# A hybrid encoder layer on one core: order of requests in the column stage, order of staging in the scan

## What was changed

In the column stage SyncE waits for and requests the slice of `w_ada` ahead of the wait for a column's SiLU and its store. The ring for z has six slots instead of three, and ScalarE's SiLU of a tile of z and the store of it come two places later (the load keeps its place). In the scan VectorE stages the statistics of chunk c+2 during chunk c, between the two decay products of chunk c+1, and not at the head of chunk c those of chunk c+1. VectorE reads a tile of its own (`sy`), which it fills at the head of each chunk; that copy is a link of its own chain. SyncE requests `w_out` (4 MB) behind the loads of the first two chunks' sums instead of at the start of the phase.

```diff
-    OUT, ZS, Z_FIRST = 3, 3, 4
+    OUT, ZS, Z_FIRST, Z_LAG = 3, 6, 4, 3
...
                     n = place(m, c)
+                    i = n - ADA_FIRST
+                    if 0 <= i < ADA_SLOTS - ADA:
+                        sp.wait_ge(ada_used, i + 1)
+                        load_ada(i + ADA)
                     sp.wait_ge(conv_silu, n + 1)
                     base = CONV_BASE[0] if m == 0 else CONV_BASE[1] + (RUNS[m][0] - NT0) * P
                     sp.dma_start(conv_rows[:, c, base - 2:base - 2 + outputs(m)], out[:, n % OUT, 0:outputs(m)]).then_inc(stored[n % OUT], 16)
-                    i = n - ADA_FIRST - 1
-                    if 0 <= i < ADA_SLOTS - ADA:
-                        sp.wait_ge(ada_used, i + 1)
-                        load_ada(i + ADA)
                     j = n - Z_FIRST
...
-                    j = n - Z_FIRST - 2
+                    j = n - Z_FIRST - Z_LAG - 1
...
-                    j = place(m, c) - Z_FIRST - 1
+                    j = place(m, c) - Z_FIRST - Z_LAG
...
+        sy = sb("chunk_stats_for_y", [P, 2, 6, N2])
...
-            sp.dma_start(S["w_out_raw"][:, :, :], I["w_out"].rearrange("l (k p) n -> p (l k) n", p=P)).then_inc(S["w_out_loaded"], 16)
...
                 sp.dma_start(rows[0:4, p, :].bitcast(F32), R["acs"][bass.ds(c, 1)].rearrange("o d a n -> (o d a) n")).then_inc(rows_in[p], 16)
+                if isinstance(c, int) and c == 1:
+                    sp.dma_start(S["w_out_raw"][:, :, :], I["w_out"].rearrange("l (k p) n -> p (l k) n", p=P)).then_inc(S["w_out_loaded"], 16)
...
-            LINKS = 3
+            LINKS = 4
...
+            def stage_y(c, p):
+
+                loop.link(nc.vector.tensor_scalar(sy[:, p], stats[:, bass.ds(c, 1), :, :].rearrange("p o k h -> p (o k) h"), 1.0, None, ALU.mult))
...
-                    cd = sm[r, p, CD, ...
+                    cd = sy[r, p, CD, ...
...
-                ea = sm[:, p, EA, 0:H] ...
+                ea = sy[:, p, EA, 0:H] ...
...
             stage(0, 0)
+            stage(1, 1)
...
                 loop.at(c * LINKS)
-                if more:
-                    stage(c + 1, 1 - p)
+                stage_y(c, p)
                 carry_on(c, p)
                 if more:
                     weights(c + 1, 1 - p, 0)
+                    if not (isinstance(c, int) and c == NT - 2):
+                        stage(c + 2, p)
                     weights(c + 1, 1 - p, 1)
                 add_up(c, p)
```

More of the change, by code:

```diff
@@ L1457, in carry_on @@
                     r, cols = slice(g * SSM_N, (g + 1) * SSM_N), slice(g * GW, (g + 1) * GW)
-                    cd = sm[r, p, CD, g * HG:(g + 1) * HG].rearrange("p (h o) -> p h o", o=1).to_broadcast([SSM_N, HG, SSM_N])
+                    cd = sy[r, p, CD, g * HG:(g + 1) * HG].rearrange("p (h o) -> p h o", o=1).to_broadcast([SSM_N, HG, SSM_N])
                     last = nc.vector.tensor_tensor(ctmp[r, :].rearrange("p (h n) -> p h n", h=HG),
@@ L1468, in add_up @@
                 dve.wait_ge(yof_ready, c + 1)
-                ea = sm[:, p, EA, 0:H].rearrange("p (h o) -> p h o", o=1).to_broadcast([P, H, SSM_N])
+                ea = sy[:, p, EA, 0:H].rearrange("p (h o) -> p h o", o=1).to_broadcast([P, H, SSM_N])
                 loop.link(nc.vector.tensor_tensor(yt[:, p].rearrange("p (h n) -> p h n", h=H), b_o[:, :].rearrange("p (h n) -> p h n", h=H), ea, ALU.mult))
```

## What the kernel has to compute

```python
mod = (jax.nn.silu(c) @ w_ada[l] + b_ada[l]).reshape(B, N_MOD, 1, D)
n1 = rmsnorm(h, norm1_g[l]) * (1 + scale1) + shift1
proj = n1 @ w_in                                   # q, k, v, z, xbc, dt_raw
xbc = silu(conv(xbc, conv_w) + conv_b)             # 5 taps, depthwise, 768 columns
xs, Bm, Cm = split(xbc)                            # 8 heads of 64; 2 groups of 64 states
dt = softplus(dt_raw + dt_bias);  A = -exp(a_log)
y_f = ssd_scan(xs, dt[:, :, 0], A[0], Bm, Cm)      # chunks of 128, carry from chunk to chunk
y_b = flip(ssd_scan(flip(xs), flip(dt[:, :, 1]), A[1], flip(Bm), flip(Cm)))
y = (y_f + y_b + d_skip * xs) * silu(z)
mix = concatenate([attn, grouped_rmsnorm(y)]) @ w_out
```

## Where the time went without the edit

| | before |
|---|---|
| time, median of 3 runs | 3174.42 us (3172.81 to 3184.81) |
| the profiled execution | 3176.46 us, span 3174.6 us |
| PE, DVE, ACT, POOL busy | 86%, 71%, 48%, 16% of the span |
| mean granted clock of PE | 0.924 |
| column stage, 390 to 540 us | PE busy 122.61 us, DVE 70.11, ACT 29.34; clock 0.95; DMA share 0.70, 237 GB/s |
| scan, 1490 to 1680 us | PE busy 162.58 us, DVE 136.81, ACT 112.53, POOL 114.63; clock 0.93; DMA share 0.07, 24 GB/s |
| `n_run` load, `w_ada` slice, tile of z | 10.3, 5.3, 5.5 us from issue to landing (medians) |

### Profiler output for the unedited kernel

One profiled execution on the slowest core, in us unless ns is written; L12 is line 12 of the kernel. 1 busy time (PEld: TensorE's weight loads), 2 busy tenths in 40 slices (PEclk: granted clock), 3 DMA queues, 4 the chain that ended last, 5 costly groups with the idle time before them and its releaser, 6 DMA issues. The chain is left out here.

```text
span 3174.6 us, 41351 instructions
## 1 busy us (share of the span) xinstructions
PE 2738.4 (86%) x13022; PEld 1931.9 (61%) x13022; DVE 2252.9 (71%) x2353; ACT 1537.8 (48%) x2002; POOL 512.4 (16%) x365
## 2 busy tenths in 40 slices
PE   4999788669999999996886999689999999999930
PEld 3888656424444444444664888467787777777720
DVE  3666545357777877765776766578888888888856
ACT  3444212213333333344653333077777777777744
POOL 0000000000000000003660000123333333332325
PEclk8999899669999999997996999689999999999965
DMA  6544576231011011001004443476677966777357
GB/s 234 181 145 143 187 254 207 50 123 30 21 33 30 20 33 30 20 17 66 24 25 133 151 150 136 156 265 235 235 264 285 356 223 235 248 289 288 121 209 301
DMA packets 233995, 488.32 MB, mean 154 GB/s; under 512 B 22081, under 2 KB 81117, under 8 KB 230853
## 3 DMA queue, kind: packets, MB, share of 16 engines
q1 hardware_dynamic: 218509, 439.68, 40.0%
q0 software_dynamic: 15408, 47.73, 3.9%
q10 hardware_dynamic: 8, 0.01, 0.0%
HBM read 386.10 MB, written 109.65 MB: 156 GB/s over the span
## 5 line engine op out<-in xcount | busy, mean ns | idle before, releaser
L2390 DVE TENSOR_TENSOR weights_rest<-w,weights_rounded 128x2048 fp32r<-128x2048 f32 x315 | 716.3, 2287 | 115.8 <-ACT weights_rounded L2323 115.3
L2323 ACT ACTIVATE weights_rounded<-w 128x2048 fp32r x315 | 602.6, 1922 | 146.4 <-PE ps_up L2245 75.3
L1030 ACT ACTIVATE probs<-ps_scores 128x1024 f32<-128x1024 f32 x260 | 266.4, 1025 | 456.4 <-PE ps_scores L969 454.4
L1067 DVE TENSOR_REDUCE part_max<-ps_max 128x2 f32<-128x1024 f32 (+1 forms) x264 | 318.7, 1207 | 195.1 <-PE ps_max L942 195.1
L2245 PE MATMUL ps_up<-weights_rounded,block_T_rounded 128*128 128x512 f32 x832 | 336.2, 404 | 6.4 <-DVE block_T_rest L2398 6.4
L2245 PE MATMUL ps_up<-weights_rounded,block_T_rest 128*128 128x512 f32 x832 | 327.4, 394 | 0.0
L2245 PE MATMUL ps_up<-weights_rest,block_T_rounded 128*128 128x512 f32 x832 | 325.9, 392 | 0.0
L979 PE MATMUL ps_attn<-probs,v 128*64 128x512 f32 x1040 | 285.2, 628 | 0.0
L1084 DVE TENSOR_TENSOR prob_sums<-prob_sums,probs 128x1024 f32<-128x1024 f32 x192 | 233.7, 1217 | 15.4 <-ACT probs L1030 13.9
L968 PE MATMUL ps_scores<-q_rounded_twice,kT 128*128 128x512 f32 x520 | 235.7, 453 | 4.0 <-ACT q_rest_and_max L1022 2.8
L969 PE MATMUL ps_scores<-q_rest_and_max,kT 65*128 65x512 f32 x520 | 209.4, 403 | 0.0
(11 more groups left out here) (370 smaller groups left out, 5383.3 us busy)
## 6 DMA issues: line engine op xcount, KB each, us to landing
w<-in_w SPq DMA_DIRECT2D x96, 2048.0 KB, 12.0
n_run<-scratch_n SPq DMA_DIRECT2D x18, 1024.0 KB, 10.3
expert_rows<-scratch_y SPq DMA_DIRECT2D x36, 512.0 KB, 9.0
w_ada_middle<-in_w_ada SPq DMA_DIRECT2D x16, 768.0 KB, 5.3
scratch_n<-n_rounded SPq DMA_DIRECT2D x18, 512.0 KB, 2.7
scratch_n<-n_rest SPq DMA_DIRECT2D x18, 512.0 KB, 3.6
scratch_qT<-qT_stage SPq DMA_DIRECT2D x18, 512.0 KB, 3.8
q_rounded_twice<-scratch_qT SPq DMA_DIRECT2D x36, 256.0 KB, 4.3
```

What stands on the lines that cost most here:

```text
L1030: act.activation(pf[:, slot(p, n), :], ps_s[:, n % 2, :], ACT.Exp).then_inc(exp_done, 1)
L1067: nc.vector.tensor_reduce(mx[:, p, :, n // H, n % H], ps_m[:, :, 0:PART], AX.X, ALU.max).then_inc(m_taken, 1)
L2323: act.activation(split_piece(wh, s), raw_piece(s, buf[0]), ACT.Copy).then_inc(hi_done, 1)
L2390: nc.vector.tensor_tensor(split_piece(wl, s), raw_piece(s, buf), split_piece(wh, s).bitcast(F32), ALU.subtract).then_inc(lo_done, 1)
```

## Expected

TensorE was taken to bound the column stage, idle 27.4 us for `w_ada` slices behind a z loop; the scan was to give little. The sum was 3174.4 - 26 - 2 - 0.5 = 3146 us, expected between 3138 and 3157.

## Measured

Run time went down by 1.2%.

| | before | after |
|---|---|---|
| time, median of 4 runs each | 3178.42 us (3172.81 to 3184.81) | 3140.72 us (3131.82 to 3145.90) |
| ratio of the times | | 0.9878, 95% interval 0.9846 to 0.9910 |
| the profiled execution | 3176.46 us, span 3174.6 us | 3145.90 us, span 3144.0 us |
| PE, DVE, ACT, POOL busy | 86%, 71%, 48%, 16% | 87%, 72%, 49%, 16% |
| mean granted clock | 0.924 | 0.924 |

The kernel is faster by 1.22% (0.90 to 1.54%). The profiled execution of after is the slowest of its four runs, so the traces differ by 30.6 us, the medians by 37.7.

The account below looks back on a forecast made before the run.

Parts of the forecast that it names:

- the 28.5 us of its sum: Whole kernel: predicted gain, 26 us from the column stage, 2 from the scan and 0.5 from `w_out`'s move.
- TensorE's 27.4 us of waits for `w_ada`: Column stage: 11 waits, nearly all TensorE's idle time there between 390 and 540 us; 26 us taken off.
- a loop: Column stage: SyncE requests z and `w_ada` behind SiLU and store; ScalarE waits for that z, 117.0 us in 18 waits.
- The new leads of z and of `w_ada`: Column stage: two more columns for z, about one and a half for `w_ada`, both longer than a typical 5.4 us landing.
- the one and a half columns: Column stage: the extra lead claimed for `w_ada`, at about 6.9 us of TensorE time per column.
- GpSimd's 49.5 us of waits for statistics: Scan: this sum is not what the change returns, since GpSimd also waits for y and staging follows that y.
- 0.3 were counted: Scan: without the staging GpSimd could start about 0.3 us sooner in 9 of 18 chunks, 2.7 us.
- From the scan 2 us: Scan: 2.7 us from earlier GpSimd starts, less 0.7 us for VectorE's added copy and link, leaving 2.
- later request of `w_out`: Scan: gives at most the 3.4 us TensorE waited on the first sums; 0.5 us counted.
- strongest way to slower: Column stage: earlier requests crowd 4 MB row loads; TensorE waits 13.5 us for three later runs of rows; 12 us more, 3186.
- about 290 GB/s and a share of 0.86: Column stage: queue load asked for once shortened by 27 us, against 237 GB/s and 0.70 busy before.

## Afterwards

### Why the prediction was right

The prediction gave 3146 us (3138 to 3157) for a measured 3140.72 us, and 0.9% for a measured 1.22% (0.90 to 1.54%). The direction, the place and the main mechanism were right. The gain was sized too small, by how much is less sure: the 28.5 us of its sum stand against 37.7 between the medians of four runs each, and against 31.9 and 33.8 when the medians of 17 and 11 later runs of the kernel before (3172.66 and 3174.55 us) are taken. And one step named only a part of its cause.

The main cause of the outcome is the column stage: there TensorE waited 27.4 us for slices of `w_ada` and no longer does. The stage fell from 205.2 to 173.6 us, and with the column part of the change alone the kernel took 27.3 us less (22.8 to 32.0). Two delays made the slices late: in steady running their requests hung on ScalarE's wait for z, and at two places they stood behind 4 MB of rows.

- TensorE's 27.4 us of waits for `w_ada` were taken as nearly all its idle time in the column stage, and 26 us were counted. Right in kind, too small by the traces, where the stage gave 31.6 us. The term left out is the clock. Over 130 us of the stage with these waits its granted clock was 0.95 of 2.4 GHz. It fell to 1.2 GHz at the two long waits: behind the one of 8.4 us six matmuls took 1.88 us, where they otherwise took 1.03. Without waits the clock was 1.00. The same 446 or so matmuls kept TensorE busy for 102.6 us before and for 98.0 after. 27.4 + 4.6 = 32.0, which is what this part lost (130 to 98 us). The Trainium skill, "TensorE: Matmul & The Clock Gate", section "What's actually happening", says that the half rate is the default and that activity lifts it; the trace agrees, at 0.95 with idle time and 1.00 without.
- The waits were put down to a loop: the requests stand behind a column's SiLU, and ScalarE waits for z, which typically lands in 5.4 us. The loop is there, but its 5.4 us are no fixed latency. z's 256 KB were requested just behind the 768 KB of a `w_ada` slice, from the same engine. With only that order swapped, z landed in 3.2 us instead of 5.5, TensorE's waits fell from 27.4 us to 12.4 and the kernel took 17.8 us less (11.4 to 24.1). Nor is the loop all of the cause. It accounts for nine waits of 1.0 to 2.2 us, 11.9 in sum; the other 15.5 us were two waits for slices that, requested as late as the others, stood behind the 4 MB of rows of a run; one of them took 12.5 us to land. The swap took away nearly all of the nine and left 10.1 us of the two. The Trainium skill, "DMA: Bandwidth & Descriptors", section "Queues, rings and completion order", says that each of the 16 DMA engines takes the descriptors of a ring in the order in which they stand there; the two landings agree with it.
- The new leads of z and of `w_ada` were both called longer than a landing. The remedy holds, but not by that sum, since the landing didn't stay as it was: with the whole change a slice took 13.0 us to land (median), against 5.3 before. TensorE waited for none because the lead grew by more than the one and a half columns (about 10 us) counted. Before, the eighth slice was requested at 441.22 us and used at 446.43, 5.2 us later; after, it was requested at 418.94 and used at 442.88, 23.9 us later, as its request no longer stood behind a SiLU that was late itself. Each of the two leads alone gives most of the gain. Giving z alone more slots and lead took 25.1 us off, moving `w_ada`'s request alone took 22.2 us off, and the two together 27.3, not their sum. They cut the same loop at two places: the first takes ScalarE off z's landing, the second shortens that landing and gives the slices lead of their own. What the pair adds is small: the column stage took 178.5 and 178.3 us alone and 173.4 together.
- GpSimd's 49.5 us of waits for statistics were said not to be what the change returns, since GpSimd also waits for y and the staging stands right behind y. Right, and it is the step on which a reader of the list of waits would go wrong by some 44 us (49.5 against the 5.4 that the scan part alone gave). After the change GpSimd waited 49.7 us for y, and in one chunk it started 0.87 us after y did, against 1.09 before: 0.2 us sooner, where 0.3 were counted. With the first four products freed from y as well, the scan fell from 189.3 to 166.9 us and the kernel to 3119.36 us: the wait was real, and it went when both gates were open. The gate of y opened alone was not run; since the statistics are staged behind that same y, it should bring little.
- From the scan 2 us were counted. The scan part alone took 5.4 us off (0.6 to 10.2), so 2 lies inside. The trace of the whole change shows a scan 5.1 us shorter, but that proves little: four runs whose scan code was untouched took 189.2 to 192.1 us, against 194.4 in the one trace of before, and 2.4 of the 5.1 us lie in the last chunk alone, where the same 32 products took 6.93 us before and 4.58 after, and 3.68 in one trace with the scan of before and in one with the new scan. What the staging did open are pairs of chunks of 21.0 us, five of 16, where all 40 pairs with the scan of before took 21.4 or more; and ScalarE's 16.0 us of waits for the statistics, which the prediction doesn't count, are gone. In pairs of chunks the time goes with the granted clock, 21 to 21.6 us at 1.00 and 24.0 to 24.5 at 0.86, and 2.8 us of idle time of TensorE ahead of a chunk's transposes often, but not always, stood before the fall. What chooses the pattern stays open.
- For the later request of `w_out` 0.5 us were counted. TensorE waited 3.3 us for the first sums, against 3.4. It gave nothing that the trace shows.
- The strongest way to slower was that the 4 MB loads of rows make TensorE wait three times more. It did not happen. TensorE had its one wait of 13.5 us before and after. The prediction had about 290 GB/s and a share of 0.86 for some 123 us of the stage; the queues moved 296 GB/s at 0.80 over 122.5 us of it, and 325 at 0.86 over 98 us within it: there was room.

### What to carry to other kernels

When an engine waits for a DMA, look at what was requested just ahead of it from the same engine: the landing time contains what stands in front, and here a swap of two lines gave 17.8 us where the redesign of the stage gave 27.3. List the waits one by one, too: their sum hid two causes, small waits of a loop and a few long ones behind a large load. Two leads that cut one loop don't add up, so price them together. And when a wait for X is to be removed, ask which other wait of the same instruction ends at the same moment; if there is one, the time may only change its name until both are opened, as here. Last, count the clock with the idle time: TensorE without stalls also does its work at a higher mean clock.

### What the runs showed of the hardware

- A 256 KB load requested 0.47 us behind a 768 KB one landed in 5.4 to 5.6 us (medians of the kernel before, of the scan part alone and of z's lead alone); ahead of it, in 3.2 us. A 768 KB load requested 6.5 us behind 4 MB landed in 12.5 us, where the median was 5.3.
- A fall of TensorE's clock costs time on top of the idle time ahead of it: in the scan, four transposes of 128x128 took 0.61 to 0.65 us at 2.4 GHz and 1.11 us at 1.2 GHz. Two pairs of chunks of the kernel before had the same 2.8 us of idle time ahead of these transposes; the one at a mean clock of 1.00 took 21.56 us, the one at 0.86 took 24.04, 2.5 us more.
- Attention, which no kernel here changed, took 862.6 to 873.7 us from trace to trace. A single pair of traces can't settle a difference of 5 us in a kernel of 3140 us; even over 12 and 17 timed runs the 5.4 us of the scan part came with an interval of 0.6 to 10.2.
